# Nine homes instead of seven for streamed modulation weights, two of them inside another operand

### Which function is being tuned?

```python
mod = c_silu @ w_ada + b_ada                       # c: [1, 1024], w_ada: [1024, 6 * 1024]
sh1, sc1, ga1, sh2, sc2, ga2 = jnp.split(mod[:, None, :], 6, axis=-1)
h, hc = modulate(x, g_mix, sh1, sc1), modulate(xc, g_mix, sh1c, sc1c)   # token rows, context rows
proj = h @ w_in
y_a, _ = s5_mixer(proj[..., :512], (hc @ w_in[:, :512]), ...)           # scan with a carry
y_b = sgu_mixer(gelu(proj[..., 512:1536]), ...)
x = x + ga1 * merge_branches(y_a, y_b, proj[..., 1536:], w_proj_a, w_proj_b, b_gate, w_out)
h2 = modulate(x, g_ffn, sh2, sc2)
x = x + ga2 * conv_ffn(h2, w_up, conv_w, conv_b, w_down, rows, 64)
return rms_norm(x, g_final)
```

### Which lines change?

Two more homes are made in the context's half of `h_all`. Before the tiles, that half holds the gating parameters and gating weights (`ln_sb`, `sgu_w_sb`), and the first request for it waits for the gating products (`s_sgu_ps`). In these homes a partition's 1024 numbers lie in four pieces of 256 (1 KB each) with gaps; all tiles are now written as four pieces of 256. The request for tile 9 (the tenth) and so all later ones wait for the products that read the carry (`s_y8_ps`); the request for tile t waits for the sum of tile t - 9.

```diff
-MTS = 7
+MTS = 9
...
-        mod_tile = [s5_region[:, (b + 1) * D:(b + 2) * D] for b in range(MTS)]
+        mod_tile = [s5_region[:, (b + 1) * D:(b + 2) * D].rearrange("p (a n) -> p a n", a=4) for b in range(7)]
+        c_parts = c_bc.rearrange("p (a n) -> p a n", a=4)
...
+        mod_tile += [h_all[:, 4 * b:4 * b + 4, 0:TOK] for b in range(2)]
...
+                if t == 7:
+                    pool.wait_ge(s_sgu_ps, 2)
+                if t == MTS:
+                    pool.wait_ge(s_y8_ps, 2)
                 if t >= MTS:
                     pool.wait_ge(s_mt_used, t - MTS + 1)
-                pool.dma_start(mod_tile[t % MTS], mod_w[t]).then_inc(s_mt[t % MTS], 16)
+                pool.dma_start(mod_tile[t % MTS], mod_w[t].rearrange("p (a n) -> p a n", a=4)).then_inc(s_mt[t % MTS], 16)
...
-                    dve.scalar_tensor_tensor(out=mod_tile[t % MTS], in0=mod_tile[t % MTS], scalar=1.0, in1=c_bc, op0=ALU.mult, op1=ALU.mult,
+                    dve.scalar_tensor_tensor(out=mod_tile[t % MTS], in0=mod_tile[t % MTS], scalar=1.0, in1=c_parts, op0=ALU.mult, op1=ALU.mult,
                                              accum_out=mod_sum[:, t:t + 1]).then_inc(s_mt_used, 1)
```

### What did one profiled run look like?

How to read it: one execution, slowest core, us unless ns; L and a number is a source line. 1 busy time by engine, 2 the same in 40 slices (tenths; PEclk the granted TensorE clock), 3 DMA queues, 4 the chain that set the end, 5 groups by cost and what they waited for, 6 DMA issues and landing times.

```text
span 479.4 us, 7621 instructions
## 1 busy us (share of the span) xinstructions
PE 451.7 (94%) x2590; PEld 333.4 (70%) x2590; DVE 404.8 (84%) x835; ACT 105.2 (22%) x196; POOL 47.2 (10%) x78
## 2 busy tenths in 40 slices
PE   4899999999999899985999999999999999999995
PEld 1444467898888787852468888887888888444454
DVE  3799999999999597469672999999899999899654
ACT  5422444053122133000142211110111111200002
POOL 2100100004030233100000101100110110000000
PEclk9999999999999899997999999999999999999999
DMA  8993499636999999993978344434434543200002
GB/s 296 425 416 120 142 334 135 263 116 105 109 314 412 414 411 318 259 418 142 406 286 342 116 162 175 150 126 163 164 114 159 175 155 115 81 0 0 0 1 89
DMA packets 22107, 97.41 MB, mean 203 GB/s; under 512 B 6528, under 2 KB 7168, under 8 KB 13376
## 3 DMA queue, kind: packets, MB, share of 16 engines
q1 hardware_dynamic: 15024, 74.70, 44.0%
q0 software_dynamic: 5664, 20.72, 15.1%
q10 hardware_dynamic: 1392, 1.63, 1.0%
HBM read 94.44 MB, written 2.59 MB: 202 GB/s over the span
## 4 chain that ended last, share of the span: by engine, by line
PE 65%; DMA 20%; DVE 10%; issue 2%; POOL 1%; ACT 1%; DVEq 0%; ACTq 0%; POOLq 0%
PE bank L735 31%; DMA s_region<-mod_w 14%; PE bank L746 14%; DMA s_region<-k_scratch 5%; PE bank L687 4%; PE bank L463 3%; PE bank L514 3%; PE bank L499 3%; DVE s_region L1000 2%; PE bank L487 1%; PE bank L539 1%; DVE s_region L1350 1%; PE bank L528 1%; DMA a_raw<-s5raw 1%; PE bank L403 1%
## 5 line engine op out<-in xcount | busy, mean ns | idle before, releaser
L735 PE MATMUL bank<-h_all,s_region 128*128 128x256 f32 x704 | 153.5, 381 | 0.7 <-ACT ctx_region L949 0.7
L735 PEld LDWEIGHTS bank<-h_all,s_region 128*128 128x128 f32 x704 | 134.5, 191 | 19.6 <-ACT ctx_region L949 1.1
L1509 DVE SCALAR_TENSOR_TENSOR ctx_region<-ctx_region,pk_sb 128x189 f32<-128x189 f32 (+2 forms) x352 | 127.4, 435 | 0.1
L539 PE MATMUL bank<-h_all,ring_region 128*128 128x256 f32 x256 | 57.9, 388 | 0.0
L539 PEld LDWEIGHTS bank<-h_all,ring_region 128*128 128x128 f32 x256 | 49.6, 195 | 7.5 <-issue 0.6
L1350 DVE SCALAR_TENSOR_TENSOR s_region<-s_region 128x1024 f32<-128x1024 f32 x28 | 33.8, 1223 | 20.1 <-DMA s_region<-mod_w 19.7
L746 PE MATMUL bank<-s_region,ring_region 128*128 128x512 f32 (+1 forms) x132 | 47.6, 521 | 0.0
L949 ACT ACTIVATE ctx_region<-bank 128x512 f32<-128x512 f32 x22 | 13.1, 597 | 127.5 <-PE bank L735 70.9
L746 PEld LDWEIGHTS bank<-s_region,ring_region 128*128 128x128 f32 x132 | 25.1, 190 | 22.6 <-issue 21.5
L1000 DVE TENSOR_TENSOR s_region<-s_region,power 128x2048 f32<-128x2048 f32 (+1 forms) x16 | 38.0, 2419 | 0.1
L392 POOL TENSOR_TENSOR ring_region<-gates,ctx_region 128x256 f32 x22 | 17.1, 778 | 192.5 <-ACT gates L954 192.5
(11 more groups left out here) (235 smaller groups left out, 495.8 us busy)
## 6 DMA issues: line engine op xcount, KB each, us to landing
s_region<-up_w SPq DMA_DIRECT2D x33, 1024.0 KB, 4.9
ring_region<-ring_w SPq DMA_DIRECT2D x22, 1024.0 KB, 10.5
s_region<-mod_w POOLq DMA_DIRECT2D x28, 512.0 KB, 12.9
s_region<-early_w SPq DMA_DIRECT2D x4, 1024.0 KB, 21.8
s_region<-out_w SPq DMA_DIRECT2D x4, 1024.0 KB, 13.5
gates<-early_w SPq DMA_DIRECT2D x2, 1024.0 KB, 10.7
s_region<-k_scratch POOLq DMA_DIRECT2D x8, 256.0 KB, 12.7
x_region<-x_t SPq DMA_DIRECT2D x1, 1024.0 KB, 5.0
```

Source lines behind the costliest of these rows:

```text
L539: mx = pe.matmul(bank[5 - j % 2][:, mm * TOK:(mm + 1) * TOK], ring[:, u % RING, (mm * KD + k) * P:(mm * KD + k + 1) * P], h_x[:, k, :], st ...
L735: mx = pe.matmul(bank[s % 3][:, half * TOK:(half + 1) * TOK], up_ring[:, s, (half * KD + k) * P:(half * KD + k + 1) * P], h2[:, k, :], sta ...
L1509: dve.scalar_tensor_tensor(out=o, in0=a, scalar=cw[:, tile[half], (dy + 1) * 3 + dx + 1], in1=o, op0=ALU.mult, op1=ALU.add).then_inc(s_con ...
```

### What were the times without the change?

| what | value |
|---|---|
| median of three runs | 481.26 us (478.08 to 481.3) |
| profiled execution | 481.19 us, span 479.4 us |
| TensorE busy | 451.7 us (94%) |
| VectorE busy | 404.8 us (84%) |
| sums of the tiles on VectorE (L1350) | 28 x 1223 ns; idle before them 20.1 us, of which 19.7 us until a tile landed |
| requests of the tiles on GpSimd (L379) | 28; idle before them 44.1 us, until a sum freed a home |
| request of a tile to its landing | median 12.9 us (7.4 to 24.7) |
| chain that ended last, share of the tile transfers | 14% |

### What was predicted before the run?

From about 140 to 222 us the streamed modulation tiles, with the DMA behind them, were taken as the bound. A gain of about 0 and a piece cost of about 1 us on the path gave 482 us, range 477.5 to 486.

### What happened to the run time?

Change in run time: +0.72%.

The changed kernel takes 481.49 us (median of 30 runs, 479.28 to 485.83) against 480.31 us for the kernel before (median of 30, 473.14 to 481.94). The ratio is 1.0072, with a 95% interval of 1.0048 to 1.0097: slower by less than 1%. That ratio leaves out runs more than 1.5% above a kernel's fastest, which drops 17 of the 30 runs of before, whose times spread widely, and none of after, and so it makes the loss look larger than it is over all runs, where the medians give 481.49 / 480.31 = 1.0025. Over all runs the loss is 1.2 us by the medians and 1.8 us by the means; by the ratio it is about 3.4 us (0.72% of the time).

The account below looks back on a forecast made before the run.

Parts of the forecast that it names:

- No gain, because the request was not what the tiles waited for: Modulation tiles, 140 to 222 us: nine homes allow earlier requests but add no bandwidth to an in-order queue; gain about 0.
- The stall behind the store keeps its place: DMA dip to 177 GB/s at 190 to 200 us: ga1 store asked for 4 us earlier, still behind tile twenty.
- Holding the tenth tile's request until the carry is read starves nothing: Tile ten's request, held to about 165 us: no starving, since tiles eight and nine are then still to come.
- Pieces cost 0.3 us a tile, about 1 us in all: Six of 28 tiles in 1 KB pieces: 1.57 us against 1.27 each, 1.8 us at most, about 1 us on path.
- The way to the slower side, 489 us: Tiles eight, nine, 17, 18: short pieces lose turns against the ring's long ones, holding up later tiles; slower by over 1%: 0.17.

### Why was the prediction right?

**No gain, because the request was not what the tiles waited for: right, and this is the main cause.** The prediction said that the tiles' queue serves requests in order, was never empty with seven homes, and stands behind the four-byte store of ga1. The trace shows it: the last 512 KB tile was asked for 8.3 us earlier (191.27 instead of 199.58 us) and the 21st 3.5 us earlier, yet the 21st was summed at 197.69 us instead of 198.05, and the median time from request to landing rose from 12.9 us to 15.3 and 25.1. Up to the dip the DMA was full in both kernels (share 1.01 to 1.03 in the windows from 140 to 150 and 170 to 180 us). What held the tiles was shown by moving one transfer: with the ga1 store asked for behind the last tile instead of ahead of the 21st, the stretch from 190 to 200 us moves 419 GB/s instead of 119, and the kernel takes 470.93 us with nine homes and 470.3 us with seven. The store's place is worth 10.6 us with nine homes (481.49 before the move, in another round of runs) and 8.9 with seven (479.21). No gain of the homes is seen with the store in either place: with nine homes, all in whole rows, it took 479.63 us beside the kernel before's 479.21, and with the store moved 470.13 us beside 470.3. These differences are good to 1 to 2 us.

**The time itself came out closer than the reasoning deserves.** The forecast of 482 us was 0.7 us above the 481.26 from which it started, a median of three runs. Thirty runs put the kernel before at 480.31 us, so the change was 1.2 us by the medians.

**The stall behind the store keeps its place: right, but the store holds more than its queue.** The prediction put the dip of the DMA between 190 and 200 us (177 GB/s before, where the stretches ahead of it move about 400) down to that store, and held that asking for it 4 us earlier would not move it. The store was asked for at 176.17 us instead of 179.66 and landed at 197.1 instead of 195.1 us (request plus 20.9 and 15.4 us): it waits behind the twentieth tile either way. The Trainium skill says, in "DMA: Bandwidth & Descriptors", section "Queues, rings and completion order", that on each DMA engine descriptors are consumed in the order of their ring; it says so of the rings of SyncE and ScalarE. This trace agrees for GpSimd's queue: the first tile asked for behind the store landed at 197.6 us (177.07 plus 20.5), after the store. The prediction spoke of the tiles' own queue alone. In the changed kernel SyncE's queue moved nothing from 188 to 198 us either, though its weights had been asked for from 188.28 us on, and they took 18.4 us to land instead of 9.9 with the store moved. So order within one queue is not the whole mechanism. Whether the store would hold the tiles as long if it were asked for on another queue, or written in longer pieces, was not run.

**Holding the tenth tile's request until the carry is read starves nothing: right.** The tenth tile was asked for at 165.81 us instead of 158.68 and was summed at 171.63 us in both kernels.

**Pieces cost 0.3 us a tile, about 1 us in all: right, a little small.** The estimate of 1.57 us per tile against 1.27 came from the queue that loads the gating parameters and gating weights into the same half of `h_all`. A fifth of that queue's 1.31 MB (`sgu_b`, 2 x 128 KB) lands in whole rows, and other queues were at work beside it, so part of the agreement is luck. A kernel with 24 of 28 tiles in pieces cost 6.4 us, 0.27 us each, with the tiles 1.50 us apart instead of 1.28. Six are then worth 1.6 us, more than the 1 us of the prediction, because the longer transfers were on the path in full there. With only six tiles in pieces the cost is not clear of the noise: pieces against whole rows at nine homes gives 1.9 us across two rounds of runs (481.49 against 479.63) and, with the store moved, 0.8 us (470.93 against 470.13). The loss of the change, 1.2 us by the medians, is of the size that the pieces explain; that they are its only cause is not shown, and whether they cover the 3.4 us that the ratio gives stays open, since the wide spread of the kernel before enters it. The Trainium skill puts the least transfer for full rate at 512 B ("DMA: Bandwidth & Descriptors", section "Specifications"); by it, read as the length of a piece, pieces of 1 KB would cost nothing. The runs here differ: 1.50 us a tile against 1.28, and the measurement decides.

**The way to the slower side, 489 us, did not come.** It needed the pieces to lose turns against the ring's longer rows. The 17th and 18th tile, in pieces and beside ring traffic, were summed 3.99 us apart (183.26 and 187.25 us), where tiles in whole rows were 3.15 to 3.81 apart beside such traffic in the kernel before. That is 0.2 us or a little more, as at full rate, and no lost turn. The trace has no packet between 512 B and 2 KB from 138 to 225 us (of 6504 packets 758 are under 512 B, and the same 758 under 2 KB). So the pieces do not travel as packets of 1 KB that take turns with the ring's; four go in one packet of 4 KB, like a whole row, and the packet takes longer.

### What carries over to other kernels?

More buffers help only where the request is late; compare the time from request to landing before and after, and if it grows by as much as the request moved, the limit is the queue or the DMA behind it. Then look for what stands in that queue: here one 4 KB store of four-byte pieces, put ahead of eight tiles, cost nine microseconds, while two more homes gave nothing. Look at the other queues in the same stretch as well: if they move nothing either, the DMA itself is held. A home in the gaps of another operand is not free: with pieces of 1 KB each transfer of 512 KB took about 0.2 us longer.

### What did the runs show of the hardware that was not expected?

A store of 4 KB in four-byte pieces took 14.2 to 20.9 us from request to landing in the four kernels that have it among the tiles, part of it spent waiting for its turn, and the DMA fell to 119 to 253 GB/s over 10 us. The store's own packets are short: in the kernel before, the trace has 16 of 256 B, started from 186.3 to 188.8 us, each with 0.08 us. The store landed at 195.1 us. Behind its packets, sixteen 4 KB packets of tiles, started from 188.7 to 194.7 us, took 2.6 to 4.4 us each instead of 0.16, and SyncE's queue moved nothing from 185.8 to 196.8 us, with a request open since 187.16. What holds the engines after such a store, the records do not tell.

Moving the store gave more than the lost bytes (5.7 us). With it ahead, tiles and SyncE's weights, held together, went on together, and the tiles got a third of the rate, 3.76 us apart instead of 1.28: from 198 to 200 us both queues moved about the same number of packets (71 and 69), of 4 KB for the tiles and 8 KB for the weights.

The runs with the store behind the tiles also spread less: 470.35 to 471.55, 468.67 to 471.46 and 469.28 to 471.32 us over six runs each, and 474.91 to 478.19 over twelve with 24 tiles in pieces, against 473.14 to 481.94 over 30 for the kernel before. TensorE's granted clock goes with that spread: of 23 runs of the kernel before, the four under 474 us had 0.985 to 0.989 of full speed in mean, and the nine over 480 us 0.975 to 0.979. Whether the clock or the dip's varying length makes the spread was not tested.
